# A gated recurrent and attention layer: the 4,096 merge-gate columns as groups of seven products, in two places of each pass

## The diff under test

The four quarter blocks of a pair of column blocks (`i` and `i + 8` of one branch), the two token chunks and the two halves of the 2,048 channels are treated as 2x2 matrices, and Strassen's scheme gives the four gate tiles from seven products of 8 matmuls each, where there were four of 16. The sums of weight tiles (`ws`, four instructions for each group) and of the chunks of `h` (`hs`, five for each pass) are made by VectorE in bf16. Products 2 and 5 are copied out by ScalarE, their sum and two more sums per group are made by GpSimd, five by VectorE; the tanh is taken in place afterwards. All groups of branch B and its products now stand right behind attention and ahead of the recurrent blocks; the gated product of B is stored to DRAM (`pb_s`, 32 stores of 256 KB for each pass) and loaded again (`part`) when branch A is merged. The residual and the `emb` work move beside branch B's groups, four blocks of pass 0's residual beside A's. `xr` tiles 0 and 1 with their convolution move from the end of attention to behind branch B's groups, and the pace of attention's steps goes from 0.7 and 0.72 to 0.84 for each tile chunk. The buffers lie elsewhere; the third column group of `w_o` is loaded when the last `mixed` tile is written, the first two in parts during A's last groups, and the first nine output tiles go by column group.

```diff
@@ -75,7 +78,13 @@
         self.used = [0] * 8
...
+    def product(self, g, m):
+        b = min(self.zpool, key=lambda i: self.used[i])
+        self.bank[g + (m,)] = b
+        self.use(b)
+        ps, _, which, i = g
+        for n in {4: (4, 7), 3: (3,), 6: (6,)}.get(m, ()):
+            f, h = GATE_OF[n]
+            key = (ps, "mg", which, i + 8 * f, h)
+            self.gate_buf[key], self.gate_before[key] = self.gate_free.pop(0)
+        if m in (7, 6):
+            self.last_group[ps, "mg", which, i + 8 * (m == 6)] = g + (m,)
+        self.add("p", g, m)
...
+    def w_pair(self, g):
+        ps, _, which, i = g
+        for f in range(2):
+            self.w_in_slot((ps, "mg", which, i + 8 * f), 2 * self.pair + f)
+        self.pair = 1 - self.pair
 
     def w(self, tile, wide=False):
...
                 self.zpool = [0, 1, 2, 6, 7]
-            pace[0] += 0.57 if len(items) > 15 else (0.7, 0.72)[ps]
+            pace[0] += 0.57 if len(items) > 15 else 0.84
             while pace[0] >= 1.0:
...
+        def y_unit(which, c, h):
+            key = (ps, "y", which, c, h)
+            self.z(key, (ps, "y", which, c))
+            self.add("y", key)
+            gate = (ps, "mg", which, c, h)
+            self.gate_free.append((self.gate_buf[gate], gate))
+            self.unit[key] = len(self.part_of)
+            if which == 0:
+                self.part_of.append(key)
+            else:
+                self.unit_order[ps].append((c, h))
+
+        def parts(i):
+            for f, h in ((0, 1), (0, 0), (1, 0), (1, 1)) if i < 7 else ((0, 0), (1, 0), (0, 1), (1, 1)):
+                self.add("part", (ps, "y", 0, i + 8 * f, h))
+
+        def group(which, i, ys=[], aside={}):
+            g = (ps, "sm", which, i)
+            ys = list(ys)
+
+            def y():
+                if ys:
+                    y_unit(which, *ys.pop(0))
+
+            def beside(place):
+                for step in aside.get((i, place), []):
+                    self.add(*step)
+
+            if i < 7:
+                self.w_pair((ps, "sm", which, i + 1))
+            self.product(g, 2)
+            self.product(g, 5)
+            beside("wo")
+            y()
+            beside(0)
+            beside("t0")
+            self.product(g, 1)
+            y()
+            self.w_in_slot((ps, "y", which, i), 4)
+            self.product(g, 4)
+            self.product(g, 3)
+            beside(1)
+            y()
+            if i < 7:
+                self.add("ws", (ps, "sm", which, i + 1), 0)
+                self.add("ws", (ps, "sm", which, i + 1), 1)
+            self.product(g, 6)
+            y()
+            beside(2)
+            self.w_in_slot((ps, "y", which, i + 8), 5)
+            beside("t1")
+            self.product(g, 7)
+            if i < 7:
+                self.add("ws", (ps, "sm", which, i + 1), 2)
+                self.add("ws", (ps, "sm", which, i + 1), 3)
+            beside(3)
+
...
+        def emb_jobs():
+            jobs = [[("emb_consts", ps), ("x_again", (ps, "e", 0)), ("x_again", (ps, "e", 1))]]
+            for k in range(8):
+                jobs.append([("emb_stats", k)])
+                jobs.append([("emb", k)] + ([("x_again", (ps, "e", k + 2))] if k + 2 < 8 else []))
+            return jobs
...
                 ga_tile(j)
+        for j in range(12, 16):
+            ga_tile(j, sums if j > 12 else [])
+        assert not items
+        self.pair = (self.wc + 1) % RING // 2
+        self.w_pair((ps, "sm", 1, 0))
+        ga_step()
+        ga_step()
+
+        self.zpool = [0, 1, 2, 3, 4, 5] if ps == 0 else [0, 1, 2, 3, 4, 5, 6, 7]
+        self.gate_free = [(i, None) for i in range(GBUFS[1])]
+        for k in range(4):
+            self.add("ws", (ps, "sm", 1, 0), k)
+        self.add("hs", (ps, 3))
...
+        else:
+            places = [(i, k) for i in range(8) for k in (1, 3)]
+            for place, job in zip(places, res_jobs(0, 8)):
+                aside[place] = job
+        for i in range(8):
+            group(1, i, y_order(i - 1) if i else [], aside)
+        self.wc = 2 * self.pair
         self.add("wg", (ps, 0))
+        self.add("wg", (ps, 1))
         xr_tile(0)
         xr_tile(1)
-        pieces = [(ft, part) for ft in range(2) for part in range(5)]
-        for j in range(12, 16):
-            ga_tile(j, pieces)
-        assert not items
-        ga_step()
-        ga_step()
+        conv(0)
+        conv(1)
...
+        for u in y_order(7):
+            y_unit(1, *u)
 
         self.zpool = [0, 1, 2, 6, 7]
-        for f in mg_chunks(0, 0):
-            f()
         for nb in range(7):
             gates(nb, xr_chunks(2 * nb + 2))
             conv(2 * nb + 2)
...
         self.add("scan", (ps, 14))
         self.add("scan", (ps, 15))
         gr_tile(14)
         gr_tile(15)
 
-        self.zpool = [0, 1, 2, 3, 4, 5]
-        for c in range(16):
-            if c > 0:
-                for which in range(2):
-                    for f in mg_chunks(which, c):
...
+            aside[4 + q // 2, 1 + 2 * (q % 2)] = [("wo", (ps, 0, q))]
+        if ps == 0:
+            places = [(i, k) for i in range(1, 4) for k in (1, 3)]
+            for place, job in zip(places, res_jobs(4, 8)):
+                aside[place] = job
+        self.w_pair((ps, "sm", 0, 1))
+        self.w_in_slot((ps, "y", 0, 0), 4)
+        self.w_in_slot((ps, "y", 0, 8), 5)
+        for k in range(4):
+            self.add("ws", (ps, "sm", 0, 1), k)
+        for i in range(1, 8):
+            parts(i - 1)
+            group(0, i, y_order(i - 1), aside)
+        self.wc = 2 * self.pair
+        parts(7)
+        for u in ((7, 0), (15, 0), (7, 1), (15, 1)):
+            y_unit(0, *u)
+
         for cg in range(2, 4):
             for q in range(4):
                 self.add("wo", (ps, cg, q))
@@ -456,15 +563,14 @@
             self.z((ps, "o", tb, cg))
             self.add("o", (ps, "o", tb, cg))
 
+        for cg in range(3):
+            for tb in range(3):
+                out(tb, cg)
+        if ps == 0:
+            self.add("h_again", 0)
         for tb in range(3):
-            out(tb, 0)
-            out(tb, 1)
-        for tb in range(3):
-            out(tb, 2)
             out(tb, 3)
             self.add("final", (ps, tb))
-            if ps == 0 and tb == 0:
-                self.add("h_again", 0)
         for tb in range(3, 8):
             for cg in range(4):
...
-
-    wo01 = sb([2, 16, 512], BF16, F0)
-    wo23 = [sb([2, 16, 512], BF16, regs[i]) for i in range(2)]
+    xr = sb([2, 3 + WX], F32, F0)
+    xc = sb([2, WX], F32, F0 + 8352)
...
+    def operands(g, m):
+        ps, _, which, i = g
+        c, c8 = wz[plan.slot[ps, "mg", which, i]], wz[plan.slot[ps, "mg", which, i + 8]]
+        return {1: (SB2, HS[ps][0]), 2: (SB01[:, 1], half_h(ps, 0, 0)), 3: (c[:, 0:8], HS[ps][1]), 4: (c8[:, 8:16], HS[ps][2]),
+                5: (SB01[:, 0], half_h(ps, 1, 1)), 6: (c8[:, 0:8], HS[ps][3]), 7: (c[:, 8:16], HS[ps][4])}[m]
...
+                elif kind == "p":
+                    g, m = rest
+                    ps, _, which, i = g
+                    b = plan.bank[g + (m,)]
+                    lhs, rhs = operands(g, m)
+                    if m in (3, 4):
+                        for f in range(2):
+                            tile = (ps, "mg", which, i + 8 * f)
+                            w.wait_ge(w_in[plan.slot[tile]], tile)
+                    else:
+                        w.wait_ge(dve_ws, g + ({1: 1, 7: 2, 6: 3}.get(m, 0),))
+                    take(b)
+                    if m not in (2, 5):
+                        w.wait_ge(dve_hs, (ps, {1: 0, 3: 1, 4: 2, 6: 3, 7: 4}[m]))
+                    for kc in range(8):
+                        mm = e.matmul(BK[b], lhsT=lhs[:, kc, :], rhs=rhs[:, kc, :], start=kc == 0, stop=kc == 7)
+                    mm.then_inc(pe_m.sem, pe_m.step(g + (m,)))
+                    freed[b] = [(act_copy if m in (2, 5) else dve_m, g + (m,))]
...
+                elif kind == "p":
+                    g, m = rest
+                    ps, _, which, i = g
+                    if m in (2, 5):
+                        w.wait_ge(pe_m, g + (m,))
+                        if i > 0:
+                            w.wait_ge(dve_m, group_before(g) + ({2: 4, 5: 3}[m],))
+                        elif which == 0:
+                            w.wait_ge(dve_conv, (ps, 15))
+                        else:
+                            w.wait_ge(pe_o, (ps, 3, 7, 0))
+                        e.activation(out=(s2, s5)[m == 5][which], in_=BK[plan.bank[g + (m,)]], func=AF.Identity).then_inc(act_copy.sem, act_copy.step(g + (m,)))
+                    for n in {3: (4,), 6: (3, 6), 7: (7,)}.get(m, ()):
+                        f, h = GATE_OF[n]
+                        out_key = (ps, "mg", which, i + 8 * f, h)
+                        t = TMG + 16 * which + i + 8 * f
+                        d = gate[which][plan.gate_buf[out_key]]
+                        table("exp_and_others")
```

(174 more changed lines are left out.)

328 lines of the change are left out of this document (167 added, 161 removed).

## What the kernel has to compute

```python
def hybrid_layer(h, ...):                       # h: T = 16 meta + 2048 tokens, 2048 channels, after a LayerNorm of x
    z = h @ w_in + b_in                         # 12,800 columns
    xr, gr, q, k, v, ga, mg = jnp.split(z, [OFF_GR, OFF_Q, OFF_K, OFF_V, OFF_GA, OFF_G], axis=-1)
    hr = rg_lru(causal_depthwise_conv(xr, conv_w, conv_b), w_ra, b_ra, w_ri, b_ri, lam)
    y_a = (hr * silu(gr)) @ w_rnn_out           # branch A, 2048 x 2048
    o = sliding_window_sink_attention(rope(q), rope(k), v, sinks)
    y_b = (o * silu(ga)) @ w_attn_out           # branch B, 2048 x 2048
    g = sigmoid(mg)                             # the merge gates: 4,096 of the columns of z
    mixed = g[..., :D_MODEL] * y_a + g[..., D_MODEL:] * y_b
    out = mixed @ w_o + b_o
    return layer_norm(DEEPNORM_ALPHA * h + out, ln_g, ln_b)
```

## Where the time went without the edit

| of the profiled execution | |
|---|---|
| span, slowest of 8 cores | 2300.5 us (all cores 2294.2 to 2300.5) |
| TensorE (PE) busy | 2250.4 us, 98%, 11680 matmuls |
| VectorE (DVE) busy | 1318.3 us, 57% |
| ScalarE (ACT) busy | 838.6 us, 36% |
| GpSimd (POOL) busy | 165.9 us, 7% |
| granted TensorE clock, core 0 | 0.996 of full speed |
| chain that ended last | PE 91%, DMA 4%, ACT 2%, DVE 1% |

### Its profile

How to read it: one execution, slowest core, us unless ns; L and a number is a source line. 1 busy time by engine, 2 the same in 40 slices (tenths; PEclk the granted TensorE clock), 3 DMA queues, 4 the chain that set the end, 5 groups by cost and what they waited for, 6 DMA issues and landing times.

```text
span 2300.5 us, 32594 instructions; the slowest of 8 cores (2294.2 to 2300.5 us)
## 1 busy us (share of the span) xinstructions
PE 2250.4 (98%) x11680; PEld 1073.7 (47%) x11680; DVE 1318.3 (57%) x1705; ACT 838.6 (36%) x1214; POOL 165.9 (7%) x316
## 2 busy tenths in 40 slices
PE   5999999999999999999999999999999999999997
PEld 4544455555544444444454444444444444444443
DVE  7567776888744465112776678668884541111177
ACT  6365686566610132100013566675563000010100
POOL 0000000000000000100000000000000001100100
PEclk9999999999999999999999999999999999999999
DMA  9344334444389887667766434344446875644563
GB/s 231 77 91 80 71 65 79 74 74 83 65 216 228 196 175 153 121 109 156 225 185 122 74 74 80 68 70 82 74 78 156 221 191 105 116 81 74 99 214 127
DMA packets 92737, 279.64 MB, mean 122 GB/s; under 512 B 28564, under 2 KB 39572, under 8 KB 80148
## 3 DMA queue, kind: packets, MB, share of 16 engines
q0 software_dynamic: 44928, 160.45, 41.6%
q1 hardware_dynamic: 45060, 115.18, 15.0%
q10 hardware_dynamic: 2592, 1.93, 0.3%
HBM read 388.65 MB, written 37.75 MB: 185 GB/s over the span
## 4 chain that ended last, share of the span: by engine, by line
PE 91%; DMA 4%; ACT 2%; DVE 1%; issue 1%; SPq 0%; POOL 0%; DVEq 0%; ACTq 0%; POOLq 0%
PE ps L730 58%; PE ps L746 18%; PE ps L777 7%; DMA s_all<-w_o 3%; PE ps L854 3%; PE ps L835 2%; PE ps L839 1%; ACT s_all L890 1%; PE ps L758 1%; PE ps L810 1%; DMA s_all<-x 1%; PE ps L817 1%; DVE s_all L1292 0%; PE ps L863 0%; DVE s_all L1302 0%
## 5 line engine op out<-in xcount | busy, mean ns | idle before, releaser
L730 PE MATMUL ps<-s_all 128*128 128x512 bf16 (+2 forms) x6560 | 1382.4, 370 | 0.0
L730 PEld LDWEIGHTS ps<-s_all 128*128 128x128 bf16 x6560 | 635.7, 98 | 710.4 <-issue 13.7
L746 PE MATMUL ps<-s_all 128*128 128x512 bf16 x2048 | 449.9, 380 | 4.8 <-DVE s_all L1308 4.8
L1316 DVE SCALAR_TENSOR_TENSOR s_all<-s_all,ps 128x512 f32<-128x512 f32 x128 | 87.3, 686 | 518.6 <-PE ps L746 517.9
L1027 ACT ACTIVATE s_all<-ps,s_all 128x512 f32<-128x512 f32 x128 | 87.4, 687 | 661.9 <-PE ps L730 657.5
L746 PEld LDWEIGHTS ps<-s_all 128*128 128x128 bf16 x2048 | 200.6, 98 | 247.1 <-issue 8.0
L777 PE MATMUL ps<-s_all 128*128 128x512 bf16 x1024 | 221.7, 379 | 3.1 <-DMA s_all<-w_o 3.1
L1406 POOL DMA_DIRECT2D s_all<-w_in x196 | 104.1, 532 | 1425.8 <-PE ps L730 1382.6
L939 ACT ACTIVATE s_all<-ps 128x1024 bf16<-128x1024 f32 x128 | 123.7, 1018 | 132.1 <-PE ps L810 132.0
L777 PEld LDWEIGHTS ps<-s_all 128*128 128x128 bf16 x1024 | 100.0, 98 | 124.4 <-issue 4.0
L1261 DVE SCALAR_TENSOR_TENSOR s_all<-s_all 128x1040 f32<-128x1040 f32 (+1 forms) x96 | 124.1, 1292 | 9.7
(11 more groups left out here) (110 smaller groups left out, 1710.9 us busy)
## 6 DMA issues: line engine op xcount, KB each, us to landing
s_all<-w_in POOLq DMA_DIRECT2D x196, 512.0 KB, 5.3
s_all<-x SPq DMA_DIRECT2D x32, 1024.0 KB, 8.3
s_all<-w_attn_out POOLq DMA_DIRECT2D x32, 512.0 KB, 6.2
s_all<-w_rnn_out POOLq DMA_DIRECT2D x32, 512.0 KB, 6.5
r_s<-s_all SPq DMA_DIRECT2D x16, 1024.0 KB, 5.4
s_all<-w_o POOLq DMA_DIRECT2D x32, 512.0 KB, 9.5
s_all<-r_s SPq DMA_DIRECT2D x16, 1024.0 KB, 6.5
out<-s_all SPq DMA_DIRECT2D x15, 1024.0 KB, 4.2
```

What stands on the lines that cost most here:

```text
L730: mm = e.matmul(bank[:, 0:n], lhsT=wt[:, kc, :], rhs=HT[ps][:, kc, cs:cs + n], start=kc == 0, stop=kc == 15)
L746: mm = e.matmul(bank, lhsT=wt[:, kc, :], rhs=src[:, kc, 512 * h:512 * h + 512], start=kc == 0, stop=kc == 15)
L1316: e.scalar_tensor_tensor(out=d, in0=d, scalar=1.0, in1=BK[plan.bank[key]], op0=ALU.add, op1=ALU.mult).then_inc(dve_y.sem, dve_y.step(key))
```

## Timing with the edit

Change in run time: +9.9%.

The changed kernel takes 2528.73 us, median of 5 runs, where the kernel before, run beside it, takes 2301.22: the ratio is 1.0987, 95% interval 1.0974 to 1.1. It was forecast to be faster.

What follows compares the result with a forecast made beforehand. TensorE was taken to bound the kernel: 55 us of matmuls saved, less 5, 8, 8 and 4, gives 30, raised to 35 us because some losses would be hidden. Forecast 2266 us, range 2249 to 2289, faster with chance 0.91.

Steps and rivals of the forecast that it cites:

- 55 us of matmuls go: In the merge gates of both passes, 2048 matmuls become 1792: 256 at 0.215 us, 55 us, go.
- VectorE has room for a group, and is nearly full only beside the LayerNorm, 5 us in all: Per group VectorE needs about 12 of TensorE's 25.8 us, beside pass 0's LayerNorm some 24.5; guessed cost 5 us in all.
- Entry into branch B's groups in each pass, 4 us twice: At each pass's entry into branch B, first weight sums stand behind attention's last gates: some 4 us twice.
- The third column group of w_o, 4 us twice: Its load starts after the last merged tile, with six output tiles (20.7 us) ahead: some 4 us twice.
- The moved recurrent start, 2 us a pass: Moving the start of the recurrent part may cost 2 us a pass.
- The sentence for the other side: Slower if copies and sums, or gate buffers awaiting stores, hold TensorE over 1.8 us per group; chance 0.06.

## Afterwards

### Why the prediction was wrong

The main cause, 85 of the 227 us: the residual of the pass, 16 blocks that are loaded, worked by VectorE and stored, now runs beside groups whose first product cannot start before VectorE has summed the next weights. VectorE takes its instructions in order. It stood still 111 us for DMA: 71.4 for stores of branch B's product and 24.6 for loads of that product ahead of branch A's merge, both issued by SyncE in one order with the residual's loads, which wait for the residual's stores, and 15.1 for the residual's loads. Late as it was, it then worked the next residual block ahead of the weight sums.

TensorE waited 112 us for weight sums, 41 of them at the entries into the groups and 71 in ten other stops. In each of these ten VectorE worked a residual block or the residual's constants (34.7 of the 71 us). With the residual left out all ten were gone, and the kernel took 2443.4 instead of 2528.7 us; its profiled execution has 71 us less idle time of TensorE and 13 us less matmul time. Work alone does not do it: with the stores of branch B's product left out and the residual kept, TensorE waited 11.0 us for weight sums in pass 1's branch B instead of 47.5. And with all work kept, but the weight sums ahead of the residual block, the stores issued by ScalarE, the transposes apart and the first recurrent weights asked for earlier, it waited 7.9 us there, and the kernel took 2417.2 us. The other losses are places of their own, and the stops of TensorE were followed by slower matmuls.

- **55 us of matmuls go: right.** 11680 became 11424, and where nothing else runs (pass 1, branch A) TensorE did 233 in 50 us, the pace of before.
- **VectorE has room for a group, and is nearly full only beside the LayerNorm, 5 us in all: the step that failed.** It counted busy time. The sums cost what was counted (113.8 us for 32 groups, 3.6 each), and with the stores on another queue, the residual's loads later, transposes apart and recurrent weights ahead VectorE worked 21 to 22 of 25 us beside the LayerNorm with TensorE full. What counts is what stands ahead of the weight sums in VectorE's order, and when it can start: the residual was in no term of the sum, and the waits for DMA were left to the sentence on when the kernel would end slower. TensorE waited 122 us for sums and copies at the groups' products, 81 of them elsewhere than at the entries: the 71 us of the ten stops, and one stop of 10.4 us for a copy of ScalarE's, made only after a LayerNorm statistic for which VectorE had waited 18.6 us, until the first block of the second pass's tokens was loaded.
- **Entry into branch B's groups in each pass, 4 us twice: too small.** Branch A has such entries too, so there are four sets of groups, and each has a first one: 41 us in six waits (two of them of 3.9 us, at the second group of A), which stay with the residual and the stores left out.
- **The third column group of w_o, 4 us twice: too small.** TensorE waited 26.0 us for w_o against 3.1 before. The third group is loaded when the last merged tile is written, as foreseen, but the six output tiles ahead of it did not cover its loads: TensorE stopped 9.0 and 7.9 us for it in the two passes. In pass 0 it stopped 8.7 us more for the fourth group, which was in no term. The estimate rested on a misreading: the wait of 1.6 us a pass in the kernel before was taken for the third group's, yet it came after 124 matmuls, 16 to a tile, so in the eighth output tile, which reads the fourth group:

```profile
1064.51 26.93 PE L777 MATMUL ps<-s_all 128*128 128x512 bf16 x124
1093.06 7.28 PE L777 MATMUL ps<-s_all 128*128 128x512 bf16 x33 [1.62 <-DMA s_all<-w_o]
```

- **The moved recurrent start, 2 us a pass: too small.** TensorE waited 13.0 and 11.7 us for weight tiles of `w_in` there, since GpSimd asked for them only behind the last group's sums. Two more such waits, 7.9 and 8.0 us, follow the first group of branch A. With the recurrent tiles asked for ahead of branch B's last group, 15.3 of 40.6 us were left.
- **Transposes of the second pass's blocks: not in the sum.** Two stood one behind the other in a group, through one staging buffer; 36.7 us of waits, which went when they were set apart.
- **Slower matmuls after a stop: not in the sum.** All 29 stops of 2.9 to 13.0 us from the first group on were followed by slower matmuls. The mean granted clock fell from 0.996 to 0.95, and the matmuls took 62 us more than their count.
- **The sentence for the other side named half of the mechanism:** the chain through VectorE, and gate buffers that wait for their stores. Its limit was 1.8 us a group; measured were 122 / 32 = 3.8 us. It had a chance of 0.06, because tolerance was judged by mean load and no row was read for what TensorE needs before it can start a product.

The sum, by the two profiles: 226 us longer is -55 us of matmuls, +62 us of slower ones, +219 us of idle time, of which 122 at the groups' products, 41 for w_in, 37 for transposes, 23 more for w_o, and some 4 us less at all other places.

What stays open: the 41 us at the entries and the waits for w_o were aimed at by no run. The scheme in the old place (gates and products of both branches interleaved, nothing stored) was not run, nor an order with `w_o` and the first weight sums earlier. With residual and stores left out, transposes apart and recurrent weights ahead it still took 2358.7 us at best, so in this placement the entries, the waits for w_o and w_in and the clock still cost more than 55 us.

### What to carry to other kernels

Before work is taken off a full engine by a scheme that makes another engine feed it, list what that other engine does in order ahead of the feeding, and count its waits for DMA and its longest pieces of work there, not its share of busy time: work that was free while it only emptied banks becomes the critical path once it fills operands. Price a stop of TensorE at its length and the slower matmuls behind it (here 62 us on 219 us of idle time). Each new boundary between stages needs its first operands asked for a stage early, here four boundaries at some 8 us each took more than half of the 55 us.

### What the runs showed of the hardware

- **A stop is paid twice.** After 11.57 us of waiting 16 matmuls took 6.32 us instead of 3.62; weight loads followed each other at 0.43 us, which is the lower of the two clock levels (1.2 against 2.4 GHz). The Trainium skill, "TensorE: Matmul & The Clock Gate", section "What's actually happening", says that the throttled state is the default and that activity releases it; the trace agrees, with a granted clock of 0.88 in the stage with most stops and 1.00 in stretches without.
- **GpSimd and VectorE lengthen each other's sums.** GpSimd's sum of two 512-column tiles took 1.25 us at least and 3.18 at most; in one place, started beside a residual instruction of VectorE (in the kernel with stores moved, loads later, transposes apart and recurrent weights ahead, 2460.2 us):

```profile
1662.54 2.35 DVE L1599 SCALAR_TENSOR_TENSOR s_all<-s_all 128x2048 f32<-128x2048 f32 x1 [0.80 <-DMA s_all<-x]
1662.89 3.12 POOL L1713 TENSOR_TENSOR s_all<-s_all 128x512 f32<-128x512 f32 x1 [5.91 <-DMA pb_s<-s_all]
1665.01 3.15 DVE L1601 SCALAR_TENSOR_TENSOR s_all<-s_all 128x2048 f32<-128x2048 f32 x1
```

GpSimd's 3.12 us end 1.1 us after the first VectorE instruction, and the second, usually 2.35 us, takes 3.15. The Trainium skill, "SBUF — State Buffer", section "SBUF: two separate sides", says that a VectorE instruction with two SBUF inputs and a GpSimd instruction that reads SBUF hold one port pair in turn, for a whole instruction; these three rows agree, and the 0.8 us are small beside the waits above.
